# A decoder layer's attention on eight cores: value stage by feature blocks for all heads, third dilation group by key parity

**Profile.** The page is one execution under the profiler, slowest core; times in us unless marked ns, Lnnn a source line. Parts: engine busy times, 40 slices in busy tenths (PEclk is TensorE's granted clock), DMA queues, the critical chain, the costliest instruction groups (busy, mean ns, idle before and its releaser), DMA issues.

```text
span 352.5 us, 9126 instructions; the slowest of 8 cores (339.0 to 352.5 us)
## 1 busy us (share of the span) xinstructions
PE 319.1 (91%) x4060; PEld 277.7 (79%) x4060; DVE 141.6 (40%) x324; ACT 95.4 (27%) x252; POOL 2.5 (1%) x6
## 2 busy tenths in 40 slices
PE   0867799999999899999999997899699899999993
PEld 0202399999989799999989897799699688888782
DVE  0491412221474871510573768554000354343343
ACT  2700433131132531300332440235000142121223
POOL 2000000000000000000000000000000000000000
PEclk9999879999999999999999999789955899999997
DMA  7999999999999999999499299999994849999950
GB/s 197 324 341 345 325 335 346 339 343 342 314 315 349 347 344 342 338 340 339 144 291 324 81 311 310 324 342 344 338 315 130 284 161 320 335 330 337 419 204 30
DMA packets 15232, 105.21 MB, mean 298 GB/s; under 512 B 1685, under 2 KB 2009, under 8 KB 2777
## 3 DMA queue, kind: packets, MB, share of 16 engines
q1 hardware_dynamic: 15050, 104.55, 87.9%
q10 hardware_dynamic: 144, 0.09, 0.1%
HBM read 104.37 MB, written 0.26 MB: 297 GB/s over the span
## 4 chain that ended last, share of the span: by engine, by line
PE 84%; DMA 8%; issue 3%; DVE 2%; ACT 2%; SPq 1%; DVEq 0%
PE bank L563 12%; PE bank L672 9%; PE bank L546 9%; PE bank L534 9%; DMA ring<-in_ada 8%; PE bank L521 7%; PE bank L786 6%; PE bank L735 6%; PE bank L813 6%; PE bank L774 5%; PE bank L696 5%; PE bank L505 2%; PE bank L477 1%; PE bank L579 1%; SPq L425 1%
## 5 line engine op out<-in xcount | busy, mean ns | idle before, releaser
L563 PE MATMUL bank<-hT,ring 128*128 128x196 f32 x256 | 45.0, 328 | 0.0
L563 PEld LDWEIGHTS bank<-hT,ring 128*128 128x128 f32 x256 | 42.0, 188 | 0.0
L1018 DVE SCALAR_TENSOR_TENSOR acc<-ring,cond,acc 128x1024 f32<-128x1024 f32 x28 | 35.8, 1280 | 1.0 <-issue 0.3
L1060 DVE COPY fold<-bank 128x272 f32<-128x272 f32 (+1 forms) x40 | 19.5, 496 | 35.9 <-PE bank L534 30.3
L672 PE MATMUL bank<-p_t,rows 128*128 128x136 f32 x256 | 32.2, 289 | 1.1 <-ACT rows L882 0.7
L672 PEld LDWEIGHTS bank<-p_t,rows 128*128 128x128 f32 x256 | 31.8, 198 | 1.4 <-issue 1.4
L534 PE MATMUL bank<-q_diag,ring 128*128 128x136 f32 x256 | 31.0, 281 | 0.0
L546 PE MATMUL bank<-fold,hT 128*128 128x136 f32 x256 | 30.8, 279 | 0.0
L534 PEld LDWEIGHTS bank<-q_diag,ring 128*128 128x128 f32 x256 | 30.1, 190 | 0.2
L546 PEld LDWEIGHTS bank<-fold,hT 128*128 128x128 f32 x256 | 30.0, 188 | 0.3
L521 PE MATMUL bank<-hT,ring 128*64 128x68 f32 x768 | 28.4, 235 | 1.5 <-ACT hT L857 1.4
(11 more groups left out here) (128 smaller groups left out, 361.0 us busy)
## 6 DMA issues: line engine op xcount, KB each, us to landing
ring<-in_ada SPq DMA_DIRECT2D x23, 1024.0 KB, 19.7
ring<-in_q SPq DMA_DIRECT2D x12, 1024.0 KB, 24.5
ring<-in_k SPq DMA_DIRECT2D x12, 1024.0 KB, 21.8
ring<-in_v SPq DMA_DIRECT2D x12, 1024.0 KB, 12.8
ring<-in_linear SPq DMA_DIRECT2D x9, 1024.0 KB, 11.4
ring<-in_gated SPq DMA_DIRECT2D x9, 1024.0 KB, 16.2
ring<-in_down SPq DMA_DIRECT2D x6, 1024.0 KB, 14.5
late<-in_down SPq DMA_DIRECT2D x4, 1024.0 KB, 18.1
```

The source lines that it names most:

```text
L563: last = nc.tensor.matmul(bank, strips(name)[:, p % 2, P * k:P * (k + 1)], hC[:, k, :, J_W:JK], start=k == 0, stop=k == KT - 1)
L1018: nc.vector.scalar_tensor_tensor(dst, src, scale, dst, ALU.mult, ALU.add).then_inc(acc_done, 1)
L1060: nc.vector.tensor_copy(dst, src(bank)).then_inc(wide_read[0], 1)
```

**Starting point.**

| what | value |
|---|---|
| time, median of 3 runs | 349.5 us (348.32 to 349.57) |
| span of the profiled execution, core 6 | 352.5 us |
| PE, DVE, ACT busy | 91%, 40%, 27% |
| read from HBM | 104.37 MB, 297 GB/s over the span |
| chain that ended last | PE 84%, DMA 8%, issue 3%, DVE 2%, ACT 2% |

**Reference program.**

```python
def dilated_mixture_attention(h, w_in, w_out):      # three groups: (window, dilation) = (128,1), (512,4), (2048,16)
    qkv = (h @ w_in).reshape(B, S, 3, DSW_GROUPS, DSW_HEADS, DSW_HEAD_DIM)     # 16 heads of 64
    outs, lses = [], []
    for g, (window, dilation) in enumerate(DSW_PATTERNS):
        o, lse = dilated_window_attention(qkv[:, :, 0, g], qkv[:, :, 1, g], qkv[:, :, 2, g], window, dilation)
        outs.append(o)
        lses.append(lse)
    weights = jax.nn.softmax(jnp.stack(lses, axis=0), axis=0)
    o = jnp.sum(weights[..., None] * jnp.stack(outs, axis=0), axis=0)
    return o.reshape(B, S, D_MODEL).astype(h.dtype) @ w_out
...
        h = modulate(x, norm_mix[i], sh1, sc1)
        x = x + g1[:, None, :] * dilated_mixture_attention(h, attn_w_in[j], attn_w_out[j])
        h = modulate(x, norm_ffn[i], sh2, sc2)
        x = x + g2[:, None, :] * conv_ffn(h, ...)      # up to 2 x 2816, conv of width 3, silu gate, down
    return rms_norm(x, norm_final)
```

**Patch.** The value stage takes all 16 heads at once and goes by blocks of 128 features: weigh the tokens for block k, then multiply by row block k of the value weights of all heads (the strips `v12` are cut that way), summing all pairs of heads in two banks over the eight blocks. Keys of a class are further sorted by parity; in the third group (dilation 16) a query meets only keys of its own parity, so scores and weighed tokens are done as two matmuls, one for each parity, on half of the partitions. The queries' own normed tokens are written to a tensor of their own (`hq`). The ring has 13 slots and five late ones, the ada strips take other places in the stream, and the tokens of the core are copied out of `hT` by GpSimd ahead of the scaling, where a transfer fetched them before. The matrix `folded` adds the two halves of the partitions. The output projection takes the first four pairs for all features, then the other four by halves of the features.

```diff
-NW = KW * CLS
+KW = -(-(NQ + WINDOW) // (2 * CLS))
+NW = 2 * CLS * KW
 WT = NW // 2
...
 ORDER = (1, 2, 0)
 
-ADA_BEHIND = (7, 9, 11, 12, 13, 15, 17, 19, 23, 25, 26, 27, 28, 29, 30, 31)
+ADA_BEHIND = (1, 3, 5, 7, 9, 11, 12, 13, 15, 17, 19, 21, 23, 25, 26, 27)
...
             weights += [(kind, g, BP // 2 * b + i) for kind in ("q", "k") for i in range(BP // 2)]
         weights += [("v0", BP // 2 * b + i) for i in range(BP // 2)]
-    weights += [("v12", p) for p in range(PAIRS)]
+    weights += [("v12", k) for k in range(KT)]
     ada = [("ada", s, i) for s in range(2, SECTIONS) for i in range(KT // 2)]
...
 
 
-LATE = 4
-LATE_OPEN = {PLACE["wo", 0]: 0, PLACE["wo", 1]: 1, PLACE["wo", 1] + 9: 2, PLACE["wo", 1] + 10: 3}
+LATE = 5
+LATE_OPEN = {PLACE["v0", PAIRS // 2 - 1] + RING + 1 + n: n for n in range(LATE)}
...
@@ -281,8 +266,11 @@
         parts = (slice(0, T // 2), slice(T // 2, T))
 
         hC = hT[:].rearrange("p k (c j) -> p k c j", c=CLS)
-        x_sq = ctx2[:].rearrange("p k n -> p (k n)")[:, 0:KT * T].rearrange("p (k n) -> p k n", k=KT)
-        weighed_h = (fold, ctx2)
+        hR = hT[:].rearrange("p k (c r j) -> p k c r j", c=CLS, r=2)
+        hW = hT[:].rearrange("p k (n j) -> p k n j", n=2 * CLS)[:, :, :, JP - KW:JP]
+        x_sq = rows[:].rearrange("p c n -> p (c n)").rearrange("p (k n) -> p k n", k=KT)
+        context = fold[:].rearrange("p k n -> p (k n)").rearrange("p (b g n) -> p b g n", b=2, g=2)
+        p0_t, mid_t, far_t = p_t[0:WT, 0:2], p_t[:, 2], p_t[:, 3]
         banks = [ctx.enter_context(nc.psum_tensor(f"bank{i}", [P, T], F32)) for i in range(8)]
         proj, broad, head, pair_o = banks[0:2], banks[2:4], banks[4:6], banks[6:8]
         broad4 = banks[2:6]
...
-            return by_class(weighed_h[g - 1][:, k], half)
+        def in_time(dst, r):
+            return dst.rearrange("p k (i c) -> p k c i", c=CLS)[:, :, :, (r - J_Q) % 2:QI:2]
+
+        def by_turn(src, r):
+            return src.rearrange("p k (c i) -> p k c i", c=CLS)[:, :, :, HALF_I[r]]
+
+        def score_move(half):
+            return by_class(s_key[:, 0], half)
+
+        def far_score_move(half, r):
+            at = halves[r]
+            return (s_key[at, 1].rearrange("p (h c i) -> p c h i", h=BH, c=CLS)[:, 2 * half:2 * half + 2, :, HALF_I[r]],
+                    lambda bank: bank[at, 0:2 * BH * HALF_N[r]].rearrange("p (c h i) -> p c h i", c=2, h=BH))
+
+        def mid_move(k, c):
+            return (context[:, k % 2, 0].rearrange("p (h c i) -> p c h i", h=HEADS, c=CLS)[:, c],
+                    lambda bank: bank[:, 0:HEADS * QI].rearrange("p (h i) -> p h i", h=HEADS))
+
+        def far_move(k, half, r):
+            return (context[:, k % 2, 1].rearrange("p (h c i) -> p c h i", h=HEADS, c=CLS)[:, 2 * half:2 * half + 2, :, HALF_I[r]],
+                    lambda bank: bank[:, 0:2 * HEADS * HALF_N[r]].rearrange("p (c h i) -> p c h i", c=2, h=HEADS))
 
...
-                    sp.dma_start(last_rows[:], last_in).then_inc(last_got, 16)
                 sp.dma_start(strips(name), source(name)).then_inc(slot_in[HOME[i]], 16)
...
@@ -435,7 +436,12 @@
         def _(pool):
             nc.gpsimd.memset(acc[:], 0.0).then_inc(zeroed, 1)
             nc.gpsimd.memset(q_diag[:], 0.0).then_inc(zeroed, 1)
-
+            nc.gpsimd.memset(s_key[:, 1], 0.0).then_inc(zeroed, 1)
+            for half, got in enumerate((x_in, x_in2)):
+                ks = slice(KT // 2 * half, KT // 2 * (half + 1))
+                pool.wait_ge(got, 16)
+                for r in range(2):
+                    nc.gpsimd.tensor_copy(in_time(x1[:, ks], r), hR[:, ks, :, r, JP - HALF_N[r]:JP]).then_inc(own_got, 1)
 
...
+                        pe.wait_ge((hq_act, hq_dve)[k % 2], k // 2 + 1)
                     for at in halves:
-                        last = nc.tensor.matmul(bank[at, 0:NQ].rearrange("p (c i) -> p c i", c=CLS),
-                                                strips(name)[:, n % 2, P * k + at.start:P * k + at.stop], hC[:, k, :, J_Q:JK],
-                                                start=k == 0, stop=k == KT - 1)
+                        last = nc.tensor.matmul(bank[at, 0:NQ], strips(name)[:, n % 2, P * k + at.start:P * k + at.stop],
+                                                hq[:, k], start=k == 0, stop=k == KT - 1)
                 last.then_inc(proj_full, 1)
 
...
-            def dilated_scores(b, g, half):
-
-                wide_units_read(fold_unit(b, BP * g - 1, 2))
-                bank = wide_bank(score_unit(b, g, half))
+            def folded_keys(k, c):
+                return fold[:, k].rearrange("p (h c i) -> p c h i", h=BH, c=CLS)[:, c]
+
+            def mid_scores(b, half):
+
+                if b == 0 and half == 0:
+                    pe.wait_ge(h_act, KT // 2)
+                    pe.wait_ge(h_dve, KT // 2)
+                wide_units_read(fold_unit(b, BP - 1, 2))
+                bank = wide_bank(score_unit(b, 1, half))
                 for cc in range(2):
                     c = 2 * half + cc
                     for k in range(KT):
-                        last = nc.tensor.matmul(
-                            bank[:, CQ * cc:CQ * (cc + 1)].rearrange("p (h i) -> p h i", h=BH),
-                            hC[:, k, c], fold[:, k].rearrange("p (h q) -> p h q", h=BH)[:, :, QI * c:QI * (c + 1)],
-                            start=k == 0, stop=k == KT - 1)
+                        last = nc.tensor.matmul(bank[:, CQ * cc:CQ * (cc + 1)].rearrange("p (h i) -> p h i", h=BH),
+                                                hC[:, k, c], folded_keys(k, c), start=k == 0, stop=k == KT - 1)
+                last.then_inc(wide_full, 1)
+
+            def far_scores(b, half):
+
+                wide_units_read(fold_unit(b, 2 * BP - 1, 2))
+                bank = wide_bank(score_unit(b, 2, half))
+                for cc in range(2):
+                    c = 2 * half + cc
+                    for k in range(KT):
+                        for r, at in enumerate(halves):
+                            n = BH * HALF_N[r]
+                            last = nc.tensor.matmul(bank[at, n * cc:n * (cc + 1)].rearrange("p (h i) -> p h i", h=BH),
+                                                    hR[:, k, c, r], folded_keys(k, c)[:, :, HALF_I[r]],
+                                                    start=k == 0, stop=k == KT - 1)
                 last.then_inc(wide_full, 1)
 
...
-                        nc.tensor.transpose(bank[0:WT, NQ * t:NQ * (t + 1)], pr[:, WT * t:WT * (t + 1)], ident[0:NQ, 0:NQ])
-                    for g in range(2):
-                        last = nc.tensor.transpose(bank[:, NQ * (2 + g):NQ * (3 + g)],
-                                                   pr[:, NW + JK * g:NW + JK * (g + 1)], ident[0:NQ, 0:NQ])
+                    for t, keys in enumerate((slice(0, P), slice(WT, WT + P), slice(S_MID, S_FAR))):
+                        nc.tensor.transpose(bank[:, NQ * t:NQ * (t + 1)], probs[:, h, keys], ident[0:NQ, 0:NQ])
+                    for at in halves:
+                        last = nc.tensor.matmul(bank[at, NQ * 3:NQ * 4], probs[:, h, S_FAR:NS], ident[0:NQ, 0:NQ],
+                                                start=True, stop=True)
                     last.then_inc(proj_full, 1)
 
             def first_half(b):
-                query(b, 0)
...
-                pe.wait_ge(head_read, (head_unit(b - 1, BH - 1) if b > 0 else ada_unit(1)) + 1)
+                for n in range(BP):
+                    query(b, n)
+                pe.wait_ge(head_read, (ada_unit(2) if b > 0 else ada_unit(1)) + 1)
                 if b > 0:
                     pe.wait_ge(window_read, 2 * BP * b)
                 for g in (1, 2):
                     for p in range(BP):
...
                             query(b, 7)
                     query(b, 4 * g)
                     query(b, 4 * g + 1)
-                    dilated_scores(b, g, 0)
-                    dilated_scores(b, g, 1)
+                    for half in range(2):
...
+                        else:
+                            far_scores(b, half)
 
             def all_scores(b):
                 for p in range(BP):
...
@@ -653,53 +675,68 @@
                     window(b, VALUES, p)
                     turn_values(b, p - 1)
 
-            def second_half(b):
+            def probs_read(b, p):
+
                 if b == 0:
                     pe.wait_ge(proj_read, proj_unit("probs", 0, BH - 1) + 1)
                 else:
-                    pe.wait_ge(proj_read, proj_unit("probs", 1, 0) + BH // 2)
-                    pe.wait_ge(probs_read_dve, BH // 2)
-                if b == 0:
+                    pe.wait_ge(proj_read, proj_unit("probs", 1, 0) + p + 1)
+                    pe.wait_ge(probs_read_dve, p + 1)
+
+            def o_part(pair, hd):
+                return pair_o[pair // BP][halves[hd], NQ * (pair % BP):NQ * (pair % BP + 1)]
+
+            def o_cols(pair, hd):
```

(190 more changed lines are left out.)

231 lines of the change are left out of this document (122 added, 109 removed).

**Effect.** Run time went up by 3.6%.

The changed kernel took 365.85 us (median of 4 runs, 360.03 to 374.32); the kernel before took 349.53 beside it. The ratio of the undisturbed executions is 1.036, with a 95% interval of 1.025 to 1.047: slower by 3.6%, where 6% faster had been forecast. (The ratio leaves out executions in which one die ran at a lower clock; the two medians don't.)

A forecast was written before the change was run, and what follows sets the result against it. Transfers were taken to bind, with TensorE alone near 317 us: 306 of transfers, 3 ahead, 12 behind the last strip and 8 of breaks gave 329; minus 3 for the timed median, plus 3 for clock dips: 329, range 320 to 340.

The forecast's parts named there:

- With strips at hand the projection keeps the full clock, 11 us saved: Output projection: 19.72 us at clock 0.50 behind a hole should become near 8 at full clock, 11 us saved.
- Some 8 us of remaining breaks: Weight transfers: estimated pauses left in the stream, some 8 us, added to 306 us of transfer time.
- The rival named beforehand: Value stage: strip waits idle TensorE, some core's clock falls to 0.50 for 25 us, 354 us; slower given 0.03.
- Two halves side by side, 7 us saved on the scores: Third group's scores: split by key parity, each batch falls from 7.63 us to about 4.1, 7 us saved.
- Weighing falls from 32.2 us to some 23, and the holes around it are worth 10: Value stage: third group's weighing from 16 to about 8 us, one pass replacing two, 9 saved; surrounding holes some 10.

**Why the prediction was wrong.**

The main cause: on every core the output projection, which the change hardly touches, ran for most of its time at a granted clock of 0.50 and took 18.9 us instead of 11.3 (median core). Ahead of it TensorE stood idle for 2.8 to 3.8 us inside the last value block, waiting for its own instructions, and that wait was so long because two VectorE adds were placed too late. With only those adds moved forward (and the next strip's two with them) the kernel went from 3.6% slower to 1.8% faster than before (ratio 0.982, interval 0.972 to 0.992), the projection took 11.3 us on seven cores of eight, and the median core ended at 342.5 us instead of 354.5. That is still far from the 6% forecast: another 5.5 us are lost ahead of the value stage, to the strips of `w_ada` that the change moved ahead in the stream of weights, and some terms of the sum were sized too large.

**"With strips at hand the projection keeps the full clock, 11 us saved": the step that failed.** It missed three times. The row it rested on, 19.72 us at 0.50, is from the slowest core. On the seven others the same matmuls took 11.3 us at 1.00 before, so a typical core had nothing to win there, and with the next slowest core at 346.3 us against 352.5 the kernel had some 6 us to win at most. The full clock was put at near 8 us, where 11.3 was measured. And strips at hand were not what mattered: the slowest core of the kernel before had stopped for 2.79 us in the middle of its last pair of heads, and in the changed kernel every core stopped in the middle of a block whose weights were there. TensorE's instructions come in packets of 16 KiB, and one that was needed at 253.4 us started at 254.8 and landed at 256.0, in a stretch where the weight transfers took 97.5% of the queues. In all fifteen such holes of the two kernels TensorE went on 1.2 to 1.5 us after a packet had landed. The new value stage runs two projections of narrow matmuls back to back at its end, 128 matmul instructions in about 4 us, so it asks for code at its fastest there. The Trainium skill, "Runtime: NRT & Kernel Launch", section "Instruction fetch mechanics", says that an engine refills its instruction memory in blocks of 16 KiB (256 instructions) and that crossing a block is mostly hidden; the packet size agrees with this trace, while the hole of 3.83 us, which ended 1.25 us after such a packet had landed, shows a case in which it isn't hidden.

**"Some 8 us of remaining breaks" in the transfers.** On the slowest core they stopped for about 14 us in one piece. The diff showed the reason: VectorE's adds for the ada strip behind the third v0 strip stand inside the loop over value blocks, some 20 us after the strip landed, and a queue that issues in order waits 27.7 us for that slot. The forecast counted bytes and slots and not the engine that frees the slots. The direct price of the stop was nil, since no wait for a strip is seen behind it on any core; its indirect price was the main cause. That it works through weights that come late and still pour when code is needed is the likely reading and was not measured by itself. Nor did the transfers set the time, as the sum had it with its 329 us: behind the output projection TensorE waited for no strip, neither in the changed kernel nor with the adds moved, which was itself busy for some 68 of the last 75 us.

**The rival named beforehand was nearly right.** It said that the clock falls to 0.50 on some core for 25 us of work, 354 us. Its trigger, waits for strips in the value stage, was wrong: TensorE waited for code. The rest, an idle TensorE in that stage and then half the clock, was the outcome, on every core and not on one, and the loss was given 3%. It deserved far more: the profile before had a core in just that state.

**"Two halves side by side, 7 us saved on the scores".** The two batches together are 8 to 9 us of matmuls instead of 15.3, as forecast. But a hole of 1.3 to 2.4 us, again without any wait in the code, stands in the middle of the second batch's scores on all eight cores, and one of 1.2 to 2.5 us in the first batch's. In the second batch, on the slowest core, 7.63 us became 6.42.

**"Weighing falls from 32.2 us to some 23, and the holes around it are worth 10".** A block takes 2.04 us for the second group and 1.36 for the third, 27.2 us for eight blocks at the full clock: the pairs of 64-row matmuls overlap, but take 1.36 where perfect pairs would take 1.0 (an estimate: a matmul of 272 columns took 0.51, a pair has 136 on average, and a block has four pairs). On the median core TensorE stood idle for only 5.3 us of the stage before the change, so 10 was not there to be won.

**Not in the sum at all: the ada strips moved ahead in the stream.** They were listed among the dangers and given no price. With every one of them put two places later in the stream, the value stage began at 191.5 us instead of 197.0 on the median core: 5.5 us, more than the saved scores.

What was right in part: the value stage gets shorter. With the adds moved, it takes 58.9 us on the median core against 65.0 before (196.3 to 255.2, and 190.8 to 255.8). The gain is real, about 6 us, but most of it is holes that went (TensorE idle for 0.7 us instead of 5.3) and only about 1 us is arithmetic: on core 1 weighing fell from 31.9 to 29.0 us, while turning the probabilities grew from 3.4 to 5.4 and the value projections from 17.8 to 18.9. What stands ahead of the stage takes nearly all of the gain away.

What stays open: why the projection holds a low clock in some runs when it begins with it. A hole of 3.44 us, made in the kernel before by a bare wait, let the clock fall on eight cores of eight, and it came back before the projection or within 1.7 us of its start. There the matmuls of a whole pair of heads stood between hole and projection; in the changed kernel it is half a block and the one-column sums of an ada section. This alone can't be the difference: on the slowest core of the kernel before 55 of the pair's 64 matmul instructions stood between them too, and the projection kept 0.50 for 18.8 us. Also open is why the packet of code starts so late. The Trainium skill, "TensorE: Matmul & The Clock Gate", section "HAM oscillation — how this bites in real kernels", describes waits between bursts of matmuls after which the array starts again at the low level; the eight cores of that run agree. Two cores fell to 0.50 without a hole in front when four matmuls of 128x512 had been added ahead of the last block, so a hole isn't the whole story.

**What to carry to other kernels.**

When work is moved between stages, look up for each strip of a ring which instruction frees it, and when that engine's program gets there: in a queue that issues in order, one late reader stops everything behind it. Before a low clock or a hole is booked as a saving, see on how many cores it stands; with the slowest core as the metric, a state of one core and the common state of all look alike in its profile. Ahead of a stage of matmuls with full 128x128 weights and few columns, leave no hole, and count the instructions that narrow matmuls need: here a hole inside a block without waits meant code that hadn't arrived.

**What the runs showed of the hardware.**

- An instruction packet of 16 KiB takes 0.9 to 2.4 us once it starts, and TensorE went on 1.2 to 1.5 us after it had landed, in fifteen holes of 0.3 to 3.8 us in the two kernels. Around the last value block 9.8 to 10.8 us lay between two packets in the changed kernel (core 4: 10.8) and 6.4 to 7.2 us on core 4 with the adds moved.
- Adding 3.6 us of wide matmuls (eight instructions) and taking the holes away made the kernel 3.2% faster relative to the kernel before.
- The output projection's first 64 matmul instructions of 128x68 take 7.29 us at 1.00 and 13.85 at 0.50, with TensorE shown as fully busy at both levels. Where it began at 1.00 and had no hole inside, it ended at 1.00 on all cores but two; where it began at 0.50 behind a hole, it stayed there for 15.7 us and more in the changed kernel and its variants, and for 1.7 us at most on four cores of the kernel before with a wait added.
- Two cores that ran at a granted clock of 0.81 had no hole in the last value block, where six cores at 1.00 in the same execution had holes of 2.8 to 3.6 us.
